# Norm passes through PSUM, earlier turns and drain work, and a split last scaling in a three-layer kernel

### What does this kernel compute?

```python
def rms_norm(x, w, eps=NORM_EPS):
    xf = x * lax.rsqrt(jnp.mean(x * x, axis=-1, keepdims=True) + eps)
    return xf * w

def hybrid_layer(x, ...):                      # twice
    proj = rms_norm(x, pre_w) @ w_in           # 2048 -> 5952, first columns used: c_q, c_kr, c_kv
    y_a, y_b, y_c = (differential, sliding-window, latent attention)
    y = concatenate([y_a, y_b, y_c]) * silu(gates)
    return x + rms_norm(y @ w_out, post_w)

def second_block(x, p, ...):                   # once
    proj = rmsnorm(h, norm_gain) @ w_in        # 2048 -> 4096
    ya = pool_mixer(pool_in) * silu(pool_gate)
    yb = ssm_mixer(ssm_in) * silu(ssm_gate)    # complex diagonal scan, GELU, GLU
    h = h + concatenate([ya, yb]) @ w_out
    h = h + (p @ w_ple) * sigmoid(h @ w_ple_gate)
    return rmsnorm(h, final_gain)
```

### What does the change do?

Six places change. After each `wo`, the inverse root goes to PSUM, the scaled tile goes through PSUM, and six running sums of squares with three wider sums replace fifteen sums; `first_pairs` runs the eight matmuls that need only the high part of an activation tile before the four that need the low part; the query-latent outputs are copied unscaled by ACT and scaled later by DVE. In the state-space stage the turns of step m + 1 are issued ahead of the gate copies of step m. In the last attention branch, the first `wo` unit is issued around the last value product, and its splits and low parts move ahead of the gate steps. The first residual of `wo2` is added before the low parts of `p`. The last scalings go to DVE (12 tiles) and to ACT with POOL (4 tiles), with nine output DMAs instead of four.

```diff
-            for c in range(4):
-                sp.wait_ge(fin_scaled, 4 * c + 4)
-                sp.dma_start(out[:, 4 * c:4 * c + 4, :], tiles[:, 4 * c:4 * c + 4, :]).then_inc(fin_out, 16)
-            sp.wait_ge(fin_out, 64)
-            sp.wait_ge(x_out, 32 * LAYERS)
+            for c in range(6):
+                sp.wait_ge(fin_scaled, 2 * c + 2)
+                sp.dma_start(out[:, 2 * c:2 * c + 2, :], tiles[:, 2 * c:2 * c + 2, :]).then_inc(fin_out, 16)
+                if c % 2:
+                    k = 12 + c // 2 if c < 5 else 14
+                    sp.wait_ge(pool_scaled, c // 2 + 1 if c < 5 else 4)
+                    n = 1 if c < 5 else 2
+                    sp.dma_start(out[:, k:k + n, :], tiles[:, k:k + n, :]).then_inc(fin_out, 16)
+            sp.wait_ge(fin_out, 144)
...
+            pool.wait_ge(fin_gained, 5)
+            for kt in range(12, KT):
+                pool.tensor_tensor(tiles[:, kt], tiles[:, kt], rstd[:], ALU.mult).then_inc(pool_scaled, 1)
...
-                act.wait_ge(y_ready, KT * l + (4 if i < 4 else max(8, i + 1)))
+                act.wait_ge(y_ready, KT * l + (4 if i < 4 else 6 if i < 6 else max(8, i + 1)))
...
-                    if m in GATES_AT[br]:
+                    if m in GATES_AT[br] and (br != "B" or m != 16):
                         for f in range(2):
                             gate_step(g0 + GATES_AT[br][m], f)
...
+                    if m == 17 and br == "B":
+                        for f in range(2):
+                            gate_step(g0 + GATES_AT[br][16], f)
+                        for i in range(4, 6):
+                            split_y(l, i)
+                        split_until(u0 + 8 + RING)
+
+
+            def raw_out(key, first, pairs_out):
+
+                for r in range(pairs_out):
+                    for f in range(2):
+                        act.wait_ge(mm_done, unit_end(key, 6 + r) + f + 1)
+                        act.copy(tiles[:, first + 2 * r + f], (gemm_ps, s_ps)[r][:, f, :]).then_inc(bank_taken[f], 1)
...
             through(("cq", 0), 8)
+            raw_out(("cq", 0), 4, 2)
...
-                        split_until(at[("cq", 1) if l == 0 else ("si", 0)][0] + {7: 6, 11: 8, 15: 12 if l else 14}[kt])
-                    if kt % 8 == 7:
-                        act.dma_start(x_dram[:, kt - 7:kt + 1, :], tiles[:, kt - 7:kt + 1, :]).then_inc(x_out, 16)
+                        split_until(at[("cq", 1) if l == 0 else ("si", 0)][0] + {7: 6, 11: 8, 15: 12}[kt])
+                    if kt in (7, 11, 15):
+                        part = slice(0 if kt == 7 else kt - 3, kt + 1)
+                        act.dma_start(x_dram[:, part, :], tiles[:, part, :]).then_inc(x_out[kt // 4 - 1], 16)
                 if l == LAYERS - 1:
-                    act.wait_ge(sq_sum, 15 * l + 13)
+                    act.wait_ge(sq_sum, 6 * l + 6)
                     act.dma_start(att[:, SSM_AT:SSM_AT + SSM_COLS],
                                   ssm_params[:, POLE_COLS:POLE_COLS + SSM_COLS]).then_inc(ssm_in, 16)
+                if l == 0:
+                    act.wait_ge(x_out[0], 16)
+                    raw_out(("cq", 1), 4, 2)
+                    split_until(at[("cq", 1)][0] + 14)
                 root(f"x{l + 1}")
...
             for m in range(STEPS):
-                if m:
-                    turns(m)
                 if m % 2 == 0 and m > 3:
                     gelu_square(m // 2 - 2)
                 gates_until(units_by(m) - 1)
...
                     trig(m)
                 if m % 2 == 0 and m > 3:
                     gelu(m // 2 - 2)
+                if m + 1 < STEPS:
+                    turns(m + 1)
                 gates_until(units_by(m))
...
+            for kt in range(12, KT):
+                own.link(act.activation(tiles[:, kt], tiles[:, kt], ACT.Copy, scale=C("fgain", kt)))
+                act.nop().then_inc(fin_gained, 1)
...
-            def rms(norm):
+            def rms(norm, dst=None):
 
                 to = rstd_lat if norm[0] == "c" else rstd[:]
                 dve.wait_ge(sqrt_done, NORMS[norm] + 1)
-                dve.reciprocal(to, to).then_inc(rstd_done, 1)
+                dve.reciprocal(to if dst is None else dst, to).then_inc(rstd_done, 1)
                 dve.wait_ge(rstd_done, NORMS[norm] + 1)
+
+            def scale_raw(first, count):
+
+                for k in range(first, first + count):
+                    mark = own.mark(tt(tiles[:, k], tiles[:, k], rstd[:], ALU.mult))
+                own.wait(mark)
...
+                    if m == 17 and br == "B":
+                        for i in range(4):
+                            lo_part(f"y{l}", Y_ORDER[i], 0.5, i)
                     if m == 18 and br == "B":
-                        for i in range(4):
+                        for i in range(4, 6):
                             lo_part(f"y{l}", Y_ORDER[i], 0.5, i)
...
-                    dve.wait_ge(x_out, 32 * l)
-                for r in range(2):
-                    for f in range(2):
-                        round_done(("cq", l), 6 + r, f)
-                        take(f, tiles[:, 12 + 2 * r + f], ps=s_ps if r else gemm_ps)
-                dve.wait_ge(bank_taken[0], at[("cq", l)][1] + 3)
-                dve.wait_ge(bank_taken[1], at[("cq", l)][1] + 3)
-                square_sum(12)
+                    for s in x_out[:2]:
+                        dve.wait_ge(s, 16 * l)
+                for b in bank_taken:
+                    dve.wait_ge(b, at[("cq", l)][1] + 3)
+                scale_raw(4, 4)
+                square_sum(4)
...
-                rms(f"post{l}")
+                rms(f"post{l}", o_ps[:, 0, :])
                 dve.wait_ge(x_back, 16 * (l + 1))
                 pre = [C("pre", 16 + kt) if l == 0 else C("gain2", kt) for kt in range(KT)]
                 for kt in range(KT + 2):
                     if kt < KT:
                         if kt >= 14:
                             dve.wait_ge(bank_taken[kt % 2], at[("wo", l)][1] + 9)
-                        own.link(tt(tiles[:, kt], tiles[:, kt], rstd[:], ALU.mult))
-                        stt(tiles[:, kt], tiles[:, kt], C("post", 16 * l + kt), wide[:, kt],
+                        if kt:
+                            dve.wait_ge(xnew, KT * l + kt)
+                        own.link(tt(o_ps[:, 1, :], tiles[:, kt], o_ps[:, 0, :], ALU.mult))
+                        stt(tiles[:, kt], o_ps[:, 1, :], C("post", 16 * l + kt), wide[:, kt],
                             ALU.mult, ALU.add).then_inc(xnew, 1)
                     if 1 <= kt <= KT:
                         dve.wait_ge(xnew, KT * l + kt)
                         lo_part(f"x{l + 1}", kt - 1, pre[kt - 1])
-                    if kt > 2:
+                    if 10 <= kt < 16:
                         dve.wait_ge(sq_done, KT * (l + 1) + kt - 1)
-                        if kt > 3:
-                            dve.wait_ge(sq_sum, 15 * l + kt - 3)
-                        tt(wide[:, 0], wide[:, 0], wide[:, kt - 2], ALU.add).then_inc(sq_sum, 1)
-                dve.wait_ge(sq_sum, 15 * (l + 1))
+                        if kt > 10:
+                            dve.wait_ge(sq_sum, 6 * l + kt - 10)
+                        tt(wide[:, 7], wide[:, 7], wide[:, kt - 2], ALU.add).then_inc(sq_sum, 1)
+                dve.wait_ge(sq_sum, 6 * (l + 1))
+                own.link(tt(wide_flat[:, 0:4 * T], wide_flat[:, 0:4 * T], wide_flat[:, 4 * T:8 * T], ALU.add))
+                own.link(tt(wide_flat[:, 0:2 * T], wide_flat[:, 0:2 * T], wide_flat[:, 2 * T:4 * T], ALU.add))
+                own.mark(tt(wide[:, 0], wide[:, 0], wide[:, 1], ALU.add))
+                dve.wait_ge(sq_done, KT * (l + 2))
+                own.link(tt(wide[:, 14], wide[:, 14], wide[:, 15], ALU.add))
                 dve.nop().then_inc(ssq_in, 1)
...
+            add_residual(0)
             for k in range(2):
                 dve.wait_ge(pt_hi, k + 1)
                 tt(sub_lo[:, k], t_ps[:, k, :], sub_hi[:, k].bitcast(F32), ALU.subtract).then_inc(pt_ready, 1)
-            for i in range(8):
+            for i in range(1, 8):
...
-            rms("fin")
-            for kt in range(KT):
-                stt(tiles[:, kt], tiles[:, kt], C("fgain", kt), rstd[:], ALU.mult, ALU.mult).then_inc(fin_scaled, 1)
+            dve.wait_ge(sqrt_done, NORMS["fin"] + 1)
+            dve.reciprocal(o_ps[:, 1, :], rstd[:]).then_inc(rstd_done, 1)
+            dve.wait_ge(rstd_done, NORMS["fin"] + 1)
+            dve.tensor_copy(rstd[:], o_ps[:, 1, :]).then_inc(fin_gained, 1)
+            for kt in range(12):
+                stt(tiles[:, kt], tiles[:, kt], C("fgain", kt), o_ps[:, 1, :], ALU.mult, ALU.mult).then_inc(fin_scaled, 1)
...
+                    groups = [(p, f, slice(128 * f, 128 * f + 128)) for p in range(2) for f in range(2)]
                     for k in range(UK):
-                        ready_tiles(version, 4 * j + k + 1)
-                        for p, ps in enumerate((gemm_ps, s_ps)):
```

(65 more changed lines are left out.)

### What did one profiled run look like?

One profiled execution on the slowest core, in us unless ns is written; L12 is line 12 of the kernel. 1 busy time (PEld: TensorE's weight loads), 2 busy tenths in 40 slices (PEclk: granted clock), 3 DMA queues, 4 the chain that ended last, 5 costly groups with the idle time before them and its releaser, 6 DMA issues. The chain is left out here.

```text
span 2676.4 us, 34744 instructions
## 1 busy us (share of the span) xinstructions
PE 2589.6 (97%) x12578; PEld 2084.7 (78%) x12578; DVE 1407.2 (53%) x1962; ACT 939.1 (35%) x1898; POOL 1173.3 (44%) x860
## 2 busy tenths in 40 slices
PE   8999999999999899999999999989999999999996
PEld 6787887877788678788788778868777778788885
DVE  6453136549622845313653963286799995211534
ACT  5233224226422423322432642241465443322321
POOL 6552453442344355245345234435333456455542
PEclk9999999999999999999999999999999999999998
DMA  5342342241433244234224143324322423432331
GB/s 184 100 126 70 94 126 71 78 124 41 165 99 97 78 135 130 71 87 131 66 77 124 48 159 102 94 93 152 102 87 87 144 77 118 158 97 93 102 96 76
DMA packets 253114, 278.24 MB, mean 104 GB/s; under 512 B 22848, under 2 KB 239552, under 8 KB 250560
## 3 DMA queue, kind: packets, MB, share of 16 engines
q1 hardware_dynamic: 247424, 231.77, 29.3%
q10 hardware_dynamic: 5568, 44.80, 4.2%
HBM read 246.13 MB, written 20.97 MB: 100 GB/s over the span
## 5 line engine op out<-in xcount | busy, mean ns | idle before, releaser
L578 POOL TENSOR_TENSOR w_lo<-w_raw,w_hi 128x512 fp32r<-128x512 f32 x856 | 1173.1, 1394 | 1461.7 <-ACT w_hi L591 1461.2
L1829 PE MATMUL gemm_ps<-act_hi,w_hi 128*128 128x512 f32 x2720 | 1077.7, 396 | 48.2 <-DVE act_lo L1037 36.7
L1831 PE MATMUL gemm_ps<-act_hi,w_lo 128*128 128x512 f32 x2720 | 1061.8, 390 | 0.0
L1830 PE MATMUL gemm_ps<-act_lo,w_hi 128*128 128x512 f32 x2720 | 1061.2, 390 | 0.0
L591 ACT CAST w_hi<-w_raw 128x512 fp32r<-128x512 f32 x856 | 486.5, 618 | 1263.5 <-PE gemm_ps L1831 1067.9
L1829 PEld LDWEIGHTS gemm_ps<-act_hi,w_hi 128*128 128x128 f32 x2720 | 511.7, 188 | 178.2 <-issue 50.7
L1831 PEld LDWEIGHTS gemm_ps<-act_hi,w_lo 128*128 128x128 f32 x2720 | 511.7, 188 | 108.6
L1830 PEld LDWEIGHTS gemm_ps<-act_lo,w_hi 128*128 128x128 f32 x2720 | 512.2, 188 | 103.5 <-issue 1.4
L1029 DVE TENSOR_TENSOR tiles<-gemm_ps,rstd 128x512 f32<-128x512 f32 (+1 forms) x50 | 34.1, 690 | 266.6 <-PE gemm_ps L1831 262.8
L1440 DVE COPY tiles<-gemm_ps 128x512 f32 x28 | 19.4, 692 | 179.0 <-PE gemm_ps L1831 178.5
L1774 DVE TENSOR_TENSOR tiles<-gemm_ps,att 128x512 f32<-128x512 f32 x16 | 11.0, 690 | 140.0 <-PE gemm_ps L1831 140.0
(11 more groups left out here) (398 smaller groups left out, 3027.0 us busy)
## 6 DMA issues: line engine op xcount, KB each, us to landing
w_raw<-in_w_in_dram SPq DMA_DIRECT2D x248, 512.0 KB
w_raw<-in_w_out_dram SPq DMA_DIRECT2D x96, 512.0 KB
w_raw<-in_w_ple_gate_dram SPq DMA_DIRECT2D x32, 512.0 KB
att<-tiles SPq DMA_DIRECT2D x136, 64.0 KB, 2.0
gate_scratch<-att ACTq DMA_DIRECT2D x16, 512.0 KB, 2.7
x_scratch<-tiles ACTq DMA_DIRECT2D x4, 2048.0 KB, 7.5
att<-x_scratch ACTq DMA_DIRECT2D x2, 4096.0 KB, 13.2
w_raw<-in_w_glu_dram SPq DMA_DIRECT2D x32, 256.0 KB
```

The source lines that it names most:

```text
L578: ins = pool.tensor_tensor(w_lo[:, s, k], w_raw[:, s, k], w_hi[:, s, k].bitcast(F32), ALU.subtract)
L1829: pe.matmul(ps, left_hi, right_hi, start=first, stop=False, skip_group_check=True)
L1830: pe.matmul(ps, left_hi, right_lo, start=False, stop=False, skip_group_check=True)
L1831: return pe.matmul(ps, left_lo, right_hi, start=False, stop=last, skip_group_check=True)
```

### What were the times without the change?

| what | value |
|---|---|
| time, median of 3 runs | 2681.31 us (2679.34 to 2683.26) |
| profiled execution, its own time | 2678.18 us |
| its span in the trace | 2676.4 us |
| PE busy | 2589.6 us (97%) |
| DVE busy | 1407.2 us (53%) |
| ACT busy | 939.1 us (35%) |
| POOL busy | 1173.3 us (44%) |
| mean granted TensorE clock | 0.993 of full speed |
| PE busy in 840 to 880 / 880 to 920 / 920 to 960 us | 31.32 / 35.93 / 36.51 us |
| PE busy in 1720 to 1760 / 1760 to 1800 us | 31.31 / 35.78 us |
| PE busy in 2640 us to the end | 16.22 us |

### Did it help?

The edit saved 0.99% of the run time.

The changed kernel takes 2655.14 us (median of 4 runs, 2654.34 to 2655.74) against 2681.57 us before: 26.4 us less, a ratio of 0.9901 (95% interval 0.989 to 0.9913). In the profiled executions the span fell from 2676.35 to 2652.55 us, by 23.8 us. PE's busy time hardly moved (2589.6 to 2590.0 us), so nearly all of the gain is idle time of PE.

A forecast was written before the change was run, and what follows sets the result against it. TensorE was taken to bound the kernel (2589.6 of 2676.4 us busy), so only PE's holes could be won back. Terms of 10 + 0.7 + 3.5 + 3.0 + 5 + 2 + 1.2 = 25.4 us, less 4, gave 2660 us, range 2651 to 2670.

The forecast's parts named there:

- Ten microseconds in both passages, 5 each: Passages of new x into the next layer: fewer sums and PSUM operands end PE's later waits, 5 us each, 10 in all.
- The wait of 3.5 us for query latents: PE's wait for scaled query latents: goes, 3.5 us, because ACT copies them unscaled.
- Five microseconds for the turns: Loop where PE waits 6.5 us: turns ahead of gate copies shorten it, 5 us counted.
- Three microseconds at the first residual of `wo2`: PE's wait behind the first residual of wo2: goes, 3.0 us.
- One microsecond a layer in the drain of the last attention branch: Drain of the last branch: about 1 us a layer, since the gate DMA still sets when later tiles arrive.
- The end, 1.2 us: Kernel end: starting output DMAs after two tiles gives 1.2 us, not the 2.7 us of four tiles fewer.
- The start, 0.7 us: Kernel start: PE begins on the high part, saving the low part's 0.75 us of the first wait, 0.7 us counted.
- The deduction of 4 us for new waits and second matmuls: Whole sum: 4 us taken off for added waits and the second matmul of the sum of squares.
- The other outcome that was named, about 2690 us: Every stage: ACT's in-order copies and gate steps delay weight splits, PE waits for weights, about 2690 us; chance slower 0.03.

### Why was the prediction right, and which of its steps missed?

**Main cause.** The kernel is bound by PE, and the change refills holes of PE. 15.8 of the 23.8 us that the span fell by come from the two passages, in which new x goes to the next layer's first projections (5.5 and 6.1 us), and from the query latents behind the first (4.2 us). In a passage DVE must turn out a tile of x as fast as PE eats it, twelve matmuls of 0.227 us or 2.7 us. Before, DVE needed 2.66 us a tile and up to 6.9 us while POOL worked beside it. With fewer sums a tile costs 2.05 us (starts of the residual adds 879.70, 881.75 and 883.80), and with an input in PSUM two of three passes no longer stretch from 0.7 to 1.8 us. Each alone is not enough: with the scaled tile back in SBUF each passage is 2.9 us longer, with fifteen running sums again 2.9 and 3.4 us (in the slowest of four runs, which spread over 4.2 us), with both 4.6 and 5.4. Starting PE on the high part, with both others undone, leaves 0.9 and 0.7 us of the gain, which is no more than passages vary by themselves.

**Ten microseconds in both passages, 5 each: right.** They gave 5.49 and 6.09. PE's first wait in a passage fell by 1.3 us (7.8 to 6.5) instead of the low part's 0.75 us, and the later ones (4.1 us in the first passage) are gone. What was not foreseen is the path: with the tile back in SBUF, or with fifteen sums, PE's new waits of about 1.8 us a passage are for weights, not for activations, as ACT splits weights between tiles of x.

**The wait of 3.5 us for query latents: right size, for the most part the wrong reason.** The step said that it goes because ACT copies the latents unscaled. With DVE taking and scaling them again only 1.04 us of the wait returned. Before, the scale was ready and DVE waited 3.68 us more for the store of x, which still read tiles 12 to 15; the change moved the latents to tiles 4 to 7 and split the store. That this move is worth the rest is read from DVE's wait; it was not undone by itself. The stretch gave 4.21 us, more than the wait, as PE had also run its first six matmuls after the wait at the lower clock level, 0.42 to 0.57 us apart; a second matmul in the sum of squares takes 0.86 us of the gain back (1.88 instead of 1.02).

**Five microseconds for the turns: right.** With the turns behind the gate copies again the third layer takes 5.06 us longer. The waits of DVE, which runs the scan of that loop, were larger: its idle time over six pairs of steps fell from 17.6 us (178.68 less 161.10 busy) to 5.3 (173.63 less 168.29). Of the 12.2 us that came free, 7.2 went into longer DVE work; in the passes that make the angles the longest went from 0.49 to 1.51 us. That POOL causes all of it was not tested.

**Three microseconds at the first residual of `wo2`: supported by the trace, not tested alone.** The wait is gone; the third layer gained 7.31 us, of which the turns are 5.06, and the second matmul in the sum of squares takes 0.86 back: 7.31 - 5.06 + 0.86 = 3.1.

**One microsecond a layer in the drain of the last attention branch: wrong, it was a loss.** The `wo` unit that was moved there does fill PE (a wait of 2.29 us fell to 0.90), but half of it stands ahead of the last value product, and the reload of the stored gates is issued only when that is done. So DVE starts on the reloaded gates 0.6 us later, and PE, now early, waits 1.9 us a layer for their low parts. With the old drain the two stretches that hold it were 0.66 and 0.58 us shorter. The same step had said that the gate DMA sets when later tiles arrive, and did not draw the conclusion. Layer 0 is still 0.76 us longer than before with the old drain. Of that, 0.47 us lie in the same chain (16.32 against 15.85 us up to the reloaded gates), where the granted clock from 688 to 692 us was 0.65 with the old drain put back and 1.00 before; the rest stays open.

**The end, 1.2 us: 0.73.** The reason holds: DVE saved 2.7 us of scalings, but the output DMAs, whose first was issued 0.73 us earlier, set the end, 12.2 us behind that issue in both kernels. What the term left out is the copy of the inverse root for POOL, which delays the first scaling by 0.6 us. **The start, 0.7 us:** 0.34, less than the start varies by itself. The stretch behind it gained 1.56 us that no term held, 1.27 of it a wait for weights that is gone.

**The deduction of 4 us for new waits and second matmuls: met only with the drain's loss in it.** The second matmuls took 1.7 us, and the two stretches that grew, those with the drains, did so by 1.9 us where they were to shrink by 2. The waits for gate copies, 1.8 us, are already in the third layer's gain. The other outcome that was named, about 2690 us because ACT's added work makes PE wait for weights at every stage, did not come: after the change PE waits for a weight only at the start (12.4 us, in place of 12.7 us for an activation).

The forecast of 2660 us was 5 us high. The passages and the latents gave 2.3 us more than their terms, the first layer's start 1.2 more, the end and the third layer together 1.2 less; the drain, which was to give 2 and took 1.9, used up the deduction. That makes 23.8 us where 21.4 were forecast. That the sum came so near is in part luck, as the drain's error and the deduction cancel. The other 2.6 us lie between the times, which differ by 26.4 us, and the profiled spans, which differ by 23.8.

### What carries over to other kernels?

Where one engine feeds TensorE tile by tile, compare its time per tile with TensorE's and count the stretched passes too: a part that only balances (2.66 against 2.7 us) loses every disturbance. An intermediate that goes through PSUM kept VectorE out of GpSimd's way here at no extra time per pass (0.69 and 0.75 us by either route). Before work is moved into a hole, ask what the moved work now stands in front of: if that releases a transfer, the hole is not free.

### What was not expected of the hardware?

A hole costs more than its length. Around the end of PE's first wait in the first passage the granted clock was 0.80 and 0.86 of full speed in two stretches of 10 us, and the matmuls behind the wait started 0.43 us apart (the level of 1.2 GHz) instead of 0.227 us (2.4 GHz): PE's timeline after the change.

```profile
877.78 0.77 PE L1973 MATMUL gemm_ps<-act_hi,w_hi 128*128 128x512 f32 x1 [6.54 <-ACT act_hi L838]
878.35 0.63 PE L1974 MATMUL gemm_ps<-act_hi,w_lo 128*128 128x512 f32 x1
878.77 0.63 PE L1973 MATMUL gemm_ps<-act_hi,w_hi 128*128 128x512 f32 x1
```

Up to the return to 0.23 us twelve matmuls took 5.15 us instead of 2.7, which is 2.4 us on top of the 6.5 us; in the second passage nine took 3.86 us, 1.8 us on top. The Trainium skill, "TensorE: Matmul & The Clock Gate", section "Wait — 56ns, not 53.3ns?", gives 426.7 ns from start to start of back-to-back matmuls of 512 columns at the half-rate clock, and the trace agrees; at full rate it gives 215.7 ns where these float32 matmuls, with a weight load for each, show 227, and there the measurement decides.

And a wait for weights need not be the weights' fault: with the tile of x back in SBUF, PE's new waits of 1.8 us in a passage all ended with POOL's low part of a weight. ACT's split of four tiles took 2.17 us as in the changed kernel, and POOL's subtractions behind the last tile of x took 1.75 us each instead of 1.66; but that split began 41.8 us after the first matmul of the passage instead of 37.9, because DVE was 3.9 us later with the last tile.
